# Sums of squares of the head norms: from one fp32 product each to two fp32r products of high and low parts

## The chip, the cores and the metric

The kernel runs on one core of a Trainium2 chip. The metric is the time of one execution on the device in microseconds, lower is better. Inputs and weights lie in HBM when the clock starts, and the output has to be there when it stops.

The engines of the core work side by side, each through its own program in order: PE (matrix products, results into PSUM; its loads of the stationary operand are shown apart as PEld), DVE (vector operations), ACT (activation functions and copies), POOL (GpSimd, here elementwise operations in SBUF and indirect loads) and SP (which issues loads). They wait for one another through semaphores that count up.

## The reference, cut to what matters

One layer on 256 tokens of width 1024: an RMS norm, one wide projection, three branches (attention with 8 heads of 128, a gated delta rule with 8 heads of 128, attention over a memory of 256 rows with 4 heads of 256), gates that mix the branches, an output projection, and then a feed-forward part that picks experts per token from a table of 16384 and sums their rows. The change touches the norms of the heads:

```python
mq = rope(rms_norm(split_heads(mq, MOBA_HEADS), moba_q_norm_g), pos)
mk = rope(rms_norm(split_heads(mk, MOBA_HEADS), moba_k_norm_g), pos)
...
dq = l2_norm(split_heads(dq, DN_HEADS)) * (DN_HEAD_DIM ** -0.5)
dk = l2_norm(split_heads(dk, DN_HEADS))
```

Each norm needs, per head and token, the sum of the squares over the 128 elements of the head: 256 tokens of q and 256 of k, so 512 sums for the attention norm and 512 for the delta rule's.

## The kernel before, in words

**Layout.** Activations are kept transposed: the 128 elements of a head lie on the 128 partitions, tokens along the free dimension. A sum over the elements of a head is therefore a sum over partitions, and PE makes it as a product with a 128x128 matrix of ones: it leaves the sum on every partition, ready to be multiplied with.

**Weight tiles.** Every large product is made in fp32r from high and low parts, three products for one (high x high, high x low, low x high; `product`, L1472 to L1474). Weights come in tiles of 128x1024 through three slots. For each tile SP loads (`load`), ACT copies the tile into an fp32r high part (`high`, L563), POOL subtracts it from the tile and leaves the fp32r low part (`low`, L932), and PE then makes the tile's eight k-steps of three products. ACT's `high` waits until PE is done with the tile that had the slot before (three tiles earlier). Each of the four engines has the order of all its tiles and of all else written out in its program.

**Stages.** Values of the attention (`mv`, 8 tiles); the lead stage (5 tiles: delta rule k, q, v and attention q, k of head 0); values of the memory (`kv`, 8 tiles, in which PE also makes head 0's sums of squares, after tiles 0 and 1, and its decay sums after tile 3); the loop over heads 0 to 6 and a last head 7, in which PE works on the attention and the delta rule of head h while it fills the time between the dependent steps with k-steps of the five lead tiles of head h+1 and the three gate tiles of head h; the memory heads; the branch products; the output; the routing and the experts.

**One head on PE** (`head(h)`): the products of the keys, the scores, then seven levels of a triangular inverse (each two groups of small fp32 products with DVE's copies and subtractions between), k-steps put in after each group (`fill`). Behind the last level: `dn_sums(h + 1)` (L1587 to L1589), the first solve (L1658), 2 k-steps, the cross product (L1661), 2 k-steps, `att_sums(h + 1)` (L1591 to L1593), the second solve (L1666), `decay_sums(h + 1)` (L1595 to L1599), 2 k-steps, the output of the delta rule (L1671, L1672) and the remaining 17 of 64 k-steps. The lead tiles are the first 40 k-steps; 41 are made before `dn_sums`.

**One head on ACT** (`head(h)`), from the level steps on: `silu(h + 1)` (the activation of the convolved q, k and v, and the square of q and k, L590, event `dn_sq`), `high` of the eighth tile, `evacuate_att(h + 1)` (the square of the attention's q and k out of PSUM, L595, event `att_sq`), `inverse_roots(h + 1)` (logarithm of each sum, L600 and L602, then the exponentials of minus a half, L604 and L606), `decays(h + 1)` (L622), copies of the finished output, of z and of the first gate (L566), `high` of the next head's first tile, and so on.

**One head on POOL** (`head(h)`): low parts of tiles 1 to 7 with the masks of the inverse (L947) among them, then `mask_decays(h + 1)` (L936, waits for ACT's decays), then the low part of the next head's first tile.

**DVE** in a head: the steps between PE's small products, then `rotate(h + 1)` (the rotary embedding, L1106 to L1111, waits for `att_sq`) and `normed(h + 1)` (L1116, L1119).

Of the kernel before, what the change touches and what calls it, by code (L numbers as in the profile page):

```python
# [8 lines left out]
F32R = mybir.dt.float32r  # L9
# [101 lines left out]
def hybrid_layer(nc, cst_d, where, x_d, mem_d, rows, w_in, in_tiles, a_log, dt_bias, ffn_g, w_kv, kv_tiles, branch_tiles, w_out,  # L111
                 w_q, keys1, keys2, peer_uv, out_d):
    with ExitStack() as ctx:
        def sb(name, shape, dt=F32):
            return ctx.enter_context(nc.sbuf_tensor(name, shape, dt))
# [14 lines left out]
        def region(name, first, end):  # L130
            starts_at.append(first)
            parts_of.append(sb(name, [P, end - first]))
# [3 lines left out]
            pass  # L136
        region("branch_part", AT_BRANCH, AT_Z)
        region("front", AT_Z, AT_SCRATCH)
        region("scratch", AT_SCRATCH, AT_REST)
        with nc.sbuf_tensor("branch_hi", [P, WHOLE], F32R) as branch_hi:  # L140
            pass
# [27 lines left out]
        def carve(n):  # L169
            a = taken[0]  # L170
            taken[0] += n
            assert taken[0] <= ARENA, taken[0]
            return words(a, n)

        def at(a):
            taken[0] = a
# [27 lines left out]
        ffn_cols = small[:, 300:300 + KT]  # L204
        sq2, std2, rstd2 = small[:, 260:262], small[:, 262:264], small[:, 264:266]
        wba_t = sb("wba", [P, KT, 16])


        xin = carve(2 * NC * D).rearrange("p (s n) -> p s n", s=2 * NC)
# [19 lines left out]


        HT = 2 * T
        sqm = carve(HT)
        rp1 = carve(HT)
        rp2 = carve(HT)
# [1 line left out]
        sm = carve(384)  # L236
        pr = carve(384)
        BT = carve(LEVELS * T).rearrange("p (s n) -> p s n", s=LEVELS)
        mqk = carve(2 * HT)
        mqk4 = mqk.rearrange("p (a i t) -> p a i t", a=2, i=2)  # L240
        msq = carve(2 * HT)
        sqd = carve(HT)
        mx = carve(8)
        assert taken[0] <= AT_REST, taken[0]
        at(AT_REST)
        pT = carve(384)
        vtok = carve(T)
# [15 lines left out]


        mv = BT[:, 0:2, :].rearrange("p s n -> p (s n)")
        at(AT_SCRATCH)
        mstd = carve(HT)
        mpr = carve(HT)
        mpT = carve(HT)
# [145 lines left out]
        for n in ("att_sq", "att_gain", "att_ss", "att_std", "rope_cos", "rope_sin", "rope_sum",  # L415
                  "att_rstd", "att_qk", "scores", "masked", "maxes", "negmax", "probs", "psums", "z_silu", "dn_scaled",
                  "br_first", "br_prod", "br_sum", "sig", "x1_ready", "x1_done", "gdots",
                  "pnorm", "vtok_kept", "p_turned", "pT_ready",
                  "conv0", "conv0v", "mv_kept", "taps", "conv3", "silu", "dn_sq", "dn_ss", "dn_std", "dn_rstd", "dn_kq",
                  "Gm_ready", "gdiff", "decay", "decay_masked", "dv_turned", "kq_dots0", "kq_dots1",  # L420
                  "LT_ready", "AT_ready", "B_made", "lvlY", "lvlYc", "lvlZ", "lvlX",
                  "att_out", "dn_out", "dv_kept", "sol0", "vp0", "cross", "w1_ready", "sol1", "vn_ready"):
            ev(n)
# [118 lines left out]
        def _(act):  # L542
# [43 lines left out]
            def silu(h):  # L586
                on(act, "conv3", h)
                act.activation(sl[:, :, :], cv[:, :, :], ACT.Silu).then_inc(names["silu"].sem, 1)
                on(act, "silu", h)
                act.activation(sqd, sl[:, 0:2, :].rearrange("p i t -> p (i t)"), ACT.Square).then_inc(names["dn_sq"].sem, 1)  # L590

            def evacuate_att(h, kind, i):

                act.wait_ge(tiles_done, made(*kind, i))
                act.activation(sqm, ps[:, 0, :], ACT.Square).then_inc(names["att_sq"].sem, 1)  # L595

            def inverse_roots(h):

# [62 lines left out]
                high("mv", 0, k)  # L661
            act.wait_ge(d_cols, 1)
            act.wait_ge(s_cst, 32)
            for i in range(2):
                high("lead", 0, i)
            act.wait_ge(tiles_done, made("mv", 0, 7))
# [260 lines left out]
        @block.gpsimd  # L927
        def _(pool):
            def low(kind, it, i):

                pool.wait_ge(hi_ready, made(kind, it, i))
                pool.tensor_tensor(halves[i % 3][:, 1], raw[i % 3], halves[i % 3][:, 0], ALU.subtract).then_inc(lo_ready, 1)  # L932

            def mask_decays(h):
                on(pool, "decay", h)
                pool.tensor_tensor(Dm, Dm, upto, ALU.mult).then_inc(names["decay_masked"].sem, 1)  # L936

            def head(h, last=False):
                tile = lambda i: of_head(h, i)

                low(*tile(1))
                on(pool, "LT_ready", h)
                lt2 = LT.rearrange("p (t j) -> p t j", j=P)[:, 0:3:2, :]
                for s in range(LEVELS):
                    if s == 3:
                        low(*tile(2))
                    pool.tensor_tensor(BT[:, s, :].rearrange("p (c j) -> p c j", c=NC), lt2,  # L947
                                       levels[:, s, None, :].to_broadcast([P, NC, P]), ALU.mult).then_inc(names["B_made"].sem, 1)
                for i in range(3, 7 if last else 8):
                    low(*tile(i))  # L950
                if not last:
                    mask_decays(h + 1)
                low(*of_head(h + 1, 0))

            pool.memset(zero, 0.0).then_inc(s_zero, 1)
            for k in range(3):
                low("mv", 0, k)
            pool.wait_ge(lo_ready, made("mv", 0, 7))
            for i in range(5):
                low("lead", 0, i)  # L960
            for k in range(7):
                low("kv", 0, k)
            mask_decays(0)
            low("kv", 0, 7)
            low("head", 0, 0)
            with pool.Fori(0, HEADS - 2) as h:
                head(h)
            head(HEADS - 2)
            head(HEADS - 1, True)
            for i in range(1, 8):  # L970
                low("mem", 0, i)
            for m in range(1, MEM_HEADS - 1):
                for i in range(8):
                    low("mem", m, i)
            for i in range(4):
                low("mlast", 0, i)
            for i in range(16):
                low("branch", 0, i)


            def gather(c, k):
                pool.indirect_dma_start(rows_uv[k % RING], None, peer_uv,  # L982
                                        bass.IndirectOffsetOnAxis(ap=idx[c][:, k:k + 1], axis=0)).then_inc(s_row[k % RING], 16)

            def unit_pool(n, c):

                on(pool, "idx_ready", n)
                pool.sem_inc(t_pool, 1)
                for k in range(TOPK):
                    pool.wait_ge(names["vrow"].sem, n * TOPK + (k + 1 + PRIME - RING))  # L990
                    pool.sem_inc(t_pool, 1)
                    gather(c, k)

            on(pool, "idx_ready", 0)
            for k in range(TOPK):
                if k == RING - 3:
                    pool.wait_ge(names["gdots"].sem, 2 * NC)
                if k >= RING:
                    pool.wait_ge(names["vrow"].sem, k + 1 + PRIME - RING)
                gather(0, k)  # L1000
            unit_pool(1, 1)
            with pool.Fori(1, PHEADS) as h:
                unit_pool(h * NC, 0)
                unit_pool(h * NC + 1, 1)

        @block.vector
        def _(dve):
# [176 lines left out]
            for part in ("conv0", "conv0v"):  # L1184
                for back in (1, 2, 3):
                    convolve(0, part, back)
            convolved(0)
            rotate(0)
            dve.wait_ge(s_gate, 9)
            dve.tensor_tensor(yb, yb, yc, ALU.add).then_inc(s_gate, 1)  # L1190
# [233 lines left out]
        def _(pe):  # L1424
            def done(name):
                return names[name].sem
# [158 lines left out]
                return fill  # L1585

            def dn_sums(h):  # L1587
                on(pe, "dn_sq", h)
                pe.matmul(ps[:, 1, :], ones, sqd, start=True, stop=True).then_inc(done("dn_ss"), 1)  # L1589

            def att_sums(h):  # L1591
                on(pe, "att_sq", h)
                pe.matmul(ps[:, 2, :], ones, sqm, start=True, stop=True).then_inc(done("att_ss"), 1)  # L1593

            def decay_sums(h):  # L1595
                on(pe, "Gm_ready", h)
# [4 lines left out]
            def head(h, last=False):  # L1601
# [50 lines left out]
                    ins.then_inc(done("lvlZ"), 1)  # L1652
                    fill(FILLS[3])

                if not last:
                    dn_sums(h + 1)
                on(pe, "lvlX", h * LEVELS + (LEVELS - 1))
                pe.matmul(ps[:, 4, 0:P], XT[:, 0:P], dv[:, 0:P], start=True, stop=True).then_inc(done("sol0"), 1)  # L1658
                fill(FILLS[4])
# [1 line left out]
                pe.matmul(ps[:, 3, 0:P], LT[:, P:T], vp[:, 0:P], start=True, stop=True).then_inc(done("cross"), 1)  # L1661
                fill(FILLS[4])
                if not last:
                    att_sums(h + 1)
                on(pe, "w1_ready", h)
                pe.matmul(ps[:, 4, 0:P], XT[:, P:T], w1, start=True, stop=True).then_inc(done("sol1"), 1)  # L1666
                if not last:
                    decay_sums(h + 1)
                fill(FILLS[4])
                on(pe, "vn_ready", h)  # L1670
                pe.matmul(ps[:, 4, 0:T], vn[:, 0:P], AT[:, 0:T], start=True, stop=False, skip_group_check=True)  # L1671
                pe.matmul(ps[:, 4, P:T], vn[:, P:T], AT[:, T:384], start=False, stop=True,  # L1672
# [22 lines left out]
            pe.wait_ge(dv_kept, 2)  # L1695
            for k in range(KT):
                values("kv", k, (3, 4, 6, 7), mem2)
                if k == 0:
                    dn_sums(0)
                if k == 1:  # L1700
                    att_sums(0)
                if k == 3:
                    decay_sums(0)
# [213 lines left out]
```

## Time and profile before

| | us |
|---|---|
| three runs, median | 1257.22 |
| three runs, lowest and highest | 1256.98, 1259.14 |
| the profiled execution, its time | 1255.68 |
| the profiled execution, span from first to last instruction | 1253.9 |

| engine | busy us of the span | share | instructions |
|---|---|---|---|
| PE | 1107.0 | 88% | 5405 |
| DVE | 702.7 | 56% | 1691 |
| POOL | 613.3 | 49% | 448 |
| ACT | 522.1 | 42% | 1036 |

Times in the rows below are microseconds from the start of the span, unless they are marked ns. PE's products are pipelined: the start of a record is measured, its end modelled, so two records in a row overlap, and what a product holds PE for is read from the distance between starts. An fp32 product leaves two records, an fp32r product one; its operands are shown as f32 in both cases. "idle before" is the time that the engine stood still before an instruction, with what released it.

### The profile page before, as it was taken

The numbers are of one execution on the slowest core, as the hardware profiler recorded it, in microseconds if no ns is written. First come the engines' busy times: TensorE is split into PE (matmuls) and PEld (weight loads), VectorE is DVE, ScalarE is ACT, GpSimd is POOL, SyncE is SP. The second block draws the span as 40 slices with busy tenths as digits, with TensorE's granted clock in tenths as the row PEclk, the third lists the DMA queues.
The fourth block names the chain that finished last, engine by engine and source line by source line (L and its number), as shares of the span: only waits on it lengthen the run. The fifth ranks groups of instructions, "written<-read, shape, count | busy, mean of one in ns | idle before, by whom it ended". The sixth has DMA issues, their size and how long they took to land.

```text
span 1253.9 us, 17339 instructions
## 1 busy us (share of the span) xinstructions
PE 1107.0 (88%) x5405; PEld 762.4 (61%) x5405; DVE 702.7 (56%) x1691; ACT 522.1 (42%) x1036; POOL 613.3 (49%) x448
## 2 busy tenths in 40 slices
PE   8989999999999999999878797797887978877776
PEld 5869999999998999985434253253432524322222
DVE  4535555554542333225766766676666776677554
ACT  4555556565566777512332233322333232321211
POOL 2376776567664766742234334343353433443431
PEclk9999999999999999999999999999999999999999
DMA  7353232233333433865799999999999999999996
GB/s 259 119 168 115 93 128 100 100 117 100 118 102 117 135 135 115 320 259 218 294 422 397 422 411 413 422 407 423 422 414 422 418 422 422 411 422 422 422 421 284
DMA packets 61014, 355.23 MB, mean 283 GB/s; under 512 B 7983, under 2 KB 8494, under 8 KB 27054
## 3 DMA queue, kind: packets, MB, share of 16 engines
q0 software_dynamic: 36864, 268.45, 52.0%
q1 hardware_dynamic: 24110, 86.27, 19.8%
q8 instruction: 22, 0.36, 0.1%
q14 instruction: 18, 0.15, 0.0%
HBM read 353.65 MB, written 1.05 MB: 283 GB/s over the span
## 4 chain that ended last, share of the span: by engine, by line
PE 56%; DMA 28%; issue 7%; ACT 3%; DVE 3%; POOL 3%; DVEq 0%; POOLq 0%; ACTq 0%; SPq 0%
DMA top<-peer_uv_dram,route 24%; PE ps L1821 12%; PE ps L1472 8%; PE ps L1473 8%; PE ps L1474 8%; PE ps L1784 4%; DMA front<-peer_uv_dram,route 2%; PE ps L1769 2%; PE ps L1632 2%; POOL split L932 2%; PE ps L1651 2%; PE ps L1650 2%; DMA front<-branch_tiles_dram 1%; ACT top L877 1%; ACT split L563 1%
## 5 line engine op out<-in xcount | busy, mean ns | idle before, releaser
L932 POOL TENSOR_TENSOR split<-front,split 128x1024 fp32r<-128x1024 f32 x123 | 297.6, 2432 | 174.1 <-ACT split L563 173.7
L1821 PE MATMUL ps<-top 128*128 128x512 f32 x640 | 301.2, 610 | 90.3 <-ACT top L877 90.2
L982 POOL DMA_INDIRECT top<-peer_uv_dram,route x160 | 165.4, 1034 | 255.2 <-PE ps L1821 246.2
L1821 PEld LDWEIGHTS ps<-top 128*128 128x128 f32 x640 | 116.7, 192 | 261.3 <-ACT top L877 150.5
L1331 DVE CUSTOM_DVE_ANT_0 top<-top,scratch 128x1024 f32<-128x1024 f32 x160 | 196.0, 1225 | 141.6 <-DMA top<-peer_uv_dram,route 141.6
L1472 PE MATMUL ps<-split 128*128 128x256 f32 (+1 forms) x768 | 241.2, 314 | 6.6 <-POOL split L932 3.4
L1473 PE MATMUL ps<-split 128*128 128x256 f32 (+1 forms) x768 | 224.3, 292 | 0.0
L1474 PE MATMUL ps<-split 128*128 128x256 f32 (+1 forms) x768 | 224.3, 292 | 0.0
L877 ACT ACTIVATE top<-cst,route 128x128 f32<-128x128 f32 x256 | 88.8, 394 | 273.1 <-DVE route L1339 270.6
L563 ACT ACTIVATE split<-front 128x1024 fp32r<-128x1024 f32 x128 | 133.4, 1057 | 135.0 <-PE ps L1474 108.4
L1472 PEld LDWEIGHTS ps<-split 128*128 128x128 f32 x768 | 147.0, 191 | 13.7 <-issue 8.5
L1821 PE MATMUL ps<-front,top 128*128 128x512 f32 x256 | 124.7, 610 | 32.7 <-ACT top L877 32.7
L1473 PEld LDWEIGHTS ps<-split 128*128 128x128 f32 x768 | 147.1, 192 | 3.9 <-issue 1.2
L1474 PEld LDWEIGHTS ps<-split 128*128 128x128 f32 x768 | 146.4, 191 | 2.7
L982 POOL DMA_INDIRECT front<-peer_uv_dram,route x64 | 66.5, 1040 | 133.4 <-PE ps L1821 90.0
L1821 PEld LDWEIGHTS ps<-front,top 128*128 128x128 f32 x256 | 47.4, 193 | 103.3 <-ACT top L877 52.7
L1331 DVE CUSTOM_DVE_ANT_0 front<-front,scratch 128x1024 f32<-128x1024 f32 x64 | 78.4, 1225 | 34.5 <-DMA front<-peer_uv_dram,route 32.8
L873 ACT ACTIVATE route<-route 128x2 f32<-128x2 f32 x128 | 26.0, 203 | 145.0 <-DVE route L1331 144.8
L1821 PE MATMUL ps<-scratch,top 128*128 128x512 f32 x128 | 61.4, 603 | 0.0
L1784 PE MATMUL ps<-scratch,branch_part 128*128 128x256 f32 (+1 forms) x288 | 58.5, 357 | 2.4 <-DVE scratch L1382 2.4
L1784 PEld LDWEIGHTS ps<-scratch,branch_part 128*128 128x128 f32 x288 | 50.1, 191 | 14.9 <-issue 7.8
L1472 PE MATMUL ps<-branch_hi,split 128*128 128x256 f32 x192 | 54.8, 285 | 2.3 <-POOL split L932 2.3
(266 smaller groups left out, 1600.0 us busy)
## 6 DMA issues: line engine op xcount, KB each, us to landing
front<-in_tiles_dram SPq DMA_DIRECT2D x80, 512.0 KB, 3.3
front<-branch_tiles_dram SPq DMA_DIRECT2D x24, 512.0 KB, 4.2
front<-in_w_in_dram SPq DMA_DIRECT2D x8, 512.0 KB, 4.3
front<-in_w_mem_kv_dram SPq DMA_DIRECT2D x8, 512.0 KB, 3.7
front<-kv_tiles_dram SPq DMA_DIRECT2D x8, 512.0 KB, 3.7
top<-in_w_out_dram SPq DMA_DIRECT2D x8, 512.0 KB, 6.1
rest<-peer_w_q_by_head_dram SPq DMA_DIRECT2D x3, 1024.0 KB, 8.9
gate_part<-peer_w_q_by_head_dram SPq DMA_DIRECT2D x3, 1024.0 KB, 16.2
```

What stands on the lines that cost most here:

```text
L563: act.activation(halves[i % 3][:, 0], raw[i % 3], ACT.Copy).then_inc(hi_ready, 1)
L873: act.activation(gelu[c][:, a:b], acts[c][:, a:b], ACT.Gelu_apprx_tanh).then_inc(names["gelu"].sem, 1)
L877: act.activation(diag[:, k % 8, :], ident, ACT.Copy, scale=coef[c][:, k:k + 1]).then_inc(names["diag"].sem, 1)
L932: pool.tensor_tensor(halves[i % 3][:, 1], raw[i % 3], halves[i % 3][:, 0], ALU.subtract).then_inc(lo_ready, 1)
L982: pool.indirect_dma_start(rows_uv[k % RING], None, peer_uv, bass.IndirectOffsetOnAxis(ap=idx[c][:, k:k + 1], axis=0)).then_inc(s_row[k % R ...
L1331: dve.tensor_tensor_reduce(out=row, in0=row, in1=h2[:, c, :], scale=1.0, scalar=0.0, op0=ALU.mult, op1=ALU.add, accum_out=acts[c][:, k:k + ...
L1472: pe.matmul(dst, lhs[0], rhs[0], start=first, stop=False)
L1473: pe.matmul(dst, lhs[0], rhs[1], start=False, stop=False)
L1474: return pe.matmul(dst, lhs[1], rhs[0], start=False, stop=last)
L1632: ins = pe.matmul(ps[:, 4, a:b], BT[:, s, a:b], X[:, a:b], start=True, stop=True)
L1784: ins = pe.matmul(ps[:, 6 + i, a:b], wq[par][:, k, i * P:(i + 1) * P], h2T[:, k, a:b], start=(k == 0), stop=(k == KT - 1))
L1821: ins = pe.matmul(ps[:, 2 * c + half, :], diag[:, k % 8, :], rows_uv[k % RING][:, D + half * 512:D + (half + 1) * 512], start=False, stop= ...
```

## The change

Both sums of squares are made as two fp32r products, of a high and a low part of the squares, with a matrix of ones in fp32r (`ones_r`, made once by ACT). ACT makes each square twice, once in fp32 (as before) and once in fp32r, which is the high part. The low part is the difference of the two: for heads 1 to 7 POOL makes it, in `head(h)` behind the low part of the last tile and ahead of `mask_decays`; for head 0 DVE makes it, ahead of `rotate(0)`. The products wait for the new events `dn_lo` and `att_lo` instead of `dn_sq` and `att_sq`. PE's order changes too: `dn_sums(h + 1)` moves from ahead of the first solve to where `att_sums(h + 1)` stood, and `att_sums(h + 1)` behind the decay sums and two more k-steps; in the memory values, each of head 0's sums moves one tile later. The four parts lie in a tensor `squares` over the start of the scratch region, for which some other tensors there change places; DVE's `rotate` still waits for `att_sq`, which the second of ACT's squares now signals.

```diff
+        ones_r = sb("ones_r", [P, P], F32R)
...
+        dn_sq2, att_sq2 = ([squares[:, (2 * f + i) * HT:(2 * f + i + 1) * HT] for f in range(2)] for i in range(2))
...
-                act.activation(sqd, sl[:, 0:2, :].rearrange("p i t -> p (i t)"), ACT.Square).then_inc(names["dn_sq"].sem, 1)
+                keys_ = sl[:, 0:2, :].rearrange("p i t -> p (i t)")
+                act.activation(sqd, keys_, ACT.Square)
+                act.activation(dn_sq2[0], keys_, ACT.Square).then_inc(names["dn_sq"].sem, 1)
...
-                act.activation(sqm, ps[:, 0, :], ACT.Square).then_inc(names["att_sq"].sem, 1)
+                act.activation(sqm, ps[:, 0, :], ACT.Square)
+                act.activation(att_sq2[0], ps[:, 0, :], ACT.Square).then_inc(names["att_sq"].sem, 1)
...
+            act.activation(ones_r[:, :], ones, ACT.Copy)
             for i in range(2):
                 high("lead", 0, i)
...
                 for i in range(3, 7 if last else 8):
                     low(*tile(i))
                 if not last:
+                    on(pool, "dn_sq", h + 1)
+                    pool.tensor_tensor(dn_sq2[1], sqd, dn_sq2[0], ALU.subtract).then_inc(names["dn_lo"].sem, 1)
+                    on(pool, "att_sq", h + 1)
+                    pool.tensor_tensor(att_sq2[1], sqm, att_sq2[0], ALU.subtract).then_inc(names["att_lo"].sem, 1)
                     mask_decays(h + 1)
...
             convolved(0)
+            on(dve, "dn_sq", 0)
+            dve.tensor_tensor(dn_sq2[1], sqd, dn_sq2[0], ALU.subtract).then_inc(done("dn_lo"), 1)
+            on(dve, "att_sq", 0)
+            dve.tensor_tensor(att_sq2[1], sqm, att_sq2[0], ALU.subtract).then_inc(done("att_lo"), 1)
             rotate(0)
...
             def dn_sums(h):
-                on(pe, "dn_sq", h)
-                pe.matmul(ps[:, 1, :], ones, sqd, start=True, stop=True).then_inc(done("dn_ss"), 1)
+                on(pe, "dn_lo", h)
+                pe.matmul(ps[:, 1, :], ones_r[:, :], dn_sq2[0], start=True, stop=False)
+                pe.matmul(ps[:, 1, :], ones_r[:, :], dn_sq2[1], start=False, stop=True).then_inc(done("dn_ss"), 1)
...
             def att_sums(h):
-                on(pe, "att_sq", h)
-                pe.matmul(ps[:, 2, :], ones, sqm, start=True, stop=True).then_inc(done("att_ss"), 1)
+                on(pe, "att_lo", h)
+                pe.matmul(ps[:, 2, :], ones_r[:, :], att_sq2[0], start=True, stop=False)
+                pe.matmul(ps[:, 2, :], ones_r[:, :], att_sq2[1], start=False, stop=True).then_inc(done("att_ss"), 1)
...
-                if not last:
-                    dn_sums(h + 1)
                 on(pe, "lvlX", h * LEVELS + (LEVELS - 1))
...
                 fill(FILLS[4])
                 if not last:
-                    att_sums(h + 1)
+                    dn_sums(h + 1)
                 on(pe, "w1_ready", h)
                 pe.matmul(ps[:, 4, 0:P], XT[:, P:T], w1, start=True, stop=True).then_inc(done("sol1"), 1)
                 if not last:
                     decay_sums(h + 1)
                 fill(FILLS[4])
+                if not last:
+                    att_sums(h + 1)
                 on(pe, "vn_ready", h)
...
-                if k == 0:
+                if k == 1:
                     dn_sums(0)
-                if k == 1:
+                if k == 2:
                     att_sums(0)
                 if k == 3:
                     decay_sums(0)
```

## Rows read from the trace of the kernel before

**Rows 1.** Busy time by stretch: length, then PE, PEld, DVE, ACT, POOL, clock, DMA.

```profile
168.37:206.96 38.59, 38.59 (x302) 36.60 (x300) 20.25 (x47) 22.85 (x38) 25.26 (x17) 1.00 0.32 109
```

**Rows 2.** List in order of time, PE, head 2: start, length, engine, line, operation.

```profile
194.78 1.02 PE L1589 MATMUL ps<-scratch,cst 128*128 128x512 f32 x2
195.65 0.38 PE L1658 MATMUL ps<-rest 128*128 128x128 f32 x2
...
197.52 1.02 PE L1593 MATMUL ps<-scratch,cst 128*128 128x512 f32 x2
198.38 0.38 PE L1666 MATMUL ps<-rest 128*128 128x128 f32 x2
...
206.96 1.02 PE L1607 MATMUL ps<-rest 128*128 128x512 f32 x2
```

**Rows 3.** The same list of POOL, head 2; in brackets the idle time before.

```profile
195.76 2.38 POOL L932 TENSOR_TENSOR split<-front,split 128x1024 fp32r<-128x1024 f32 x1 [2.41 <-ACT split L563]
202.19 1.26 POOL L936 TENSOR_TENSOR rest<-rest,cst 128x384 f32<-128x384 f32 x1 [4.05 <-ACT rest L622]
206.04 2.37 POOL L932 TENSOR_TENSOR split<-front,split 128x1024 fp32r<-128x1024 f32 x1 [2.59 <-ACT split L563]
```

**Rows 4.** The same list of ACT, head 2.

```profile
193.38 0.63 ACT L590 ACTIVATE scratch<-rest 128x512 f32<-128x512 f32 x1
194.62 1.06 ACT L563 ACTIVATE split<-front 128x1024 fp32r<-128x1024 f32 x1 [0.61 <-PE ps L1474]
...
198.58 0.69 ACT L602 ACTIVATE scratch<-ps,cst 128x512 f32<-128x512 f32 x1 [0.41 <-PE ps L1593]
...
202.01 0.38 ACT L566 ACTIVATE branch_part<-ps 128x256 f32 x1
204.36 0.38 ACT L566 ACTIVATE front<-ps 128x256 f32 x1 [1.97 <-PE ps L1474]
```

**Rows 5.** Groups of POOL's instructions by shape, 50 to 380 us: busy, mean ns.

```profile
L932 POOL TENSOR_TENSOR split<-front,split 128x1024 fp32r<-128x1024 f32 x74 | 176.4, 2392 | 79.2 <-ACT split L563 79.0
L947 POOL TENSOR_TENSOR scratch<-rest,cst 128x256 f32<-128x256 f32 x56 | 40.9, 764 | 0.0
```

**Rows 6.** List in order of time, PE, in the values of the memory.

```profile
64.61 0.47 PE L1472 MATMUL ps<-split 128*128 128x512 f32 x1 [1.58 <-POOL split L932]
...
66.51 0.39 PE L1474 MATMUL ps<-split 128*128 128x512 f32 x1
...
67.42 1.02 PE L1589 MATMUL ps<-scratch,cst 128*128 128x512 f32 x2
...
88.97 0.39 PE L1474 MATMUL ps<-split 128*128 128x512 f32 x1
```

**Rows 7.** List in order of time, ACT, in the values of the memory.

```profile
68.48 0.69 ACT L692 ACTIVATE rest<-ps,cst 128x512 f32<-128x512 f32 x1 [0.46 <-PE ps L1589]
69.06 1.05 ACT L563 ACTIVATE split<-front 128x1024 fp32r<-128x1024 f32 x1
72.11 0.69 ACT L695 ACTIVATE scratch<-ps,cst 128x512 f32<-128x512 f32 x1 [1.99 <-PE ps L1593]
...
74.70 1.28 ACT L700 ACT_TABLE_LOAD   x1
...
77.06 1.04 ACT L563 ACTIVATE split<-front 128x1024 fp32r<-128x1024 f32 x1
```

**Rows 8.** List in order of time, POOL, in the values of the memory.

```profile
70.19 2.46 POOL L932 TENSOR_TENSOR split<-front,split 128x1024 fp32r<-128x1024 f32 x1 [0.32 <-ACT split L563]
...
82.90 1.01 POOL L936 TENSOR_TENSOR rest<-rest,cst 128x384 f32<-128x384 f32 x1
```

**Rows 9.** List in order of time, PE, in the expert stage, with idle times.

```profile
767.31 3.70 PE L1821 MATMUL ps<-top 128*128 128x512 f32 x8 [1.90 <-ACT top L877]
...
848.63 5.40 PE L1821 MATMUL ps<-top 128*128 128x512 f32 x8 [2.83 <-ACT top L877]
```

**Rows 10.** Busy time by stretch in the expert stage, columns as in rows 1.

```profile
850.00:852.00 2.00, 2.00 (x3) 0.68 (x2) 1.10 (x1) 0.00 (x0) 0.00 (x0) 0.50 0.98 414
```

More of the change, by code:

```diff
@@ L138, in hybrid_layer @@
         region("front", AT_Z, AT_SCRATCH)
+        with nc.sbuf_tensor("squares", [P, 8 * T], F32R) as squares:
+            pass
         region("scratch", AT_SCRATCH, AT_REST)
@@ L231, in hybrid_layer @@
         HT = 2 * T
+        mqk = carve(2 * HT)
+        mqk4 = mqk.rearrange("p (a i t) -> p a i t", a=2, i=2)
+        msq = carve(2 * HT)
         sqm = carve(HT)
@@ L238, in hybrid_layer @@
         BT = carve(LEVELS * T).rearrange("p (s n) -> p s n", s=LEVELS)
-        mqk = carve(2 * HT)
-        mqk4 = mqk.rearrange("p (a i t) -> p a i t", a=2, i=2)
-        msq = carve(2 * HT)
         sqd = carve(HT)
@@ L265, in hybrid_layer @@
         mv = BT[:, 0:2, :].rearrange("p s n -> p (s n)")
-        at(AT_SCRATCH)
+        at(AT_SCRATCH + 4 * HT)
         mstd = carve(HT)
@@ L418, in hybrid_layer @@
                   "pnorm", "vtok_kept", "p_turned", "pT_ready",
-                  "conv0", "conv0v", "mv_kept", "taps", "conv3", "silu", "dn_sq", "dn_ss", "dn_std", "dn_rstd", "dn_kq",
+                  "conv0", "conv0v", "mv_kept", "taps", "conv3", "silu", "dn_sq", "dn_ss", "dn_std", "dn_rstd", "dn_kq", "dn_lo", "att_lo",
                   "Gm_ready", "gdiff", "decay", "decay_masked", "dv_turned", "kq_dots0", "kq_dots1",
```

## The prediction

> **What bounds the kernel now.** I read the page first: its busy shares (PE 88%) and its 40 slices say where PE is full, and the head of the chain that ended last says that PE carries 56% of it. Then the busy times by stretch: one head of the hybrid layer is a stretch of 38.59 us in which PE is never idle and its granted clock is 1.00 [rows 1]; all seven full heads give the same row to 0.01 us. The other three engines are busy 20 to 25 us of it. So in the heads every microsecond that PE works less is a gain, and every microsecond that PE waits is a loss: there is no PE idle time to absorb either. Then the time-ordered lists of PE, POOL and ACT around the two sums of squares in one head (the product for head 3, issued in head 2), because the change adds a POOL instruction between ACT's squares and PE's product, and only the order in POOL's queue says when that instruction can run. Then the same lists in the stage of the memory values, where head 0's sums stand. Last the idle times of PE and the granted clock behind them.
>
> **What is removed.** An fp32 product of 128x512 holds PE for 0.87 us, from the start of L1589 to that of L1658; L1593 to L1666 is 0.86 [rows 2]. Two per head: 1.73.
>
> **What is added on PE.** Two fp32r products of 128x512 for each. The trace has such products: L1472 to L1474 in the memory values, of which four start within 0.91 us, 0.2275 each [rows 6]. Four per head: 0.91. PE work falls by 0.82 us per head. If nothing waited, that would be 7 x 0.82 + 0.82 for head 0 = 6.6 us gained.
>
> **What is added on ACT.** A second square for each norm; a square of 128x512 from SBUF is 0.63 us [rows 4], and I price both at 0.6. In a head the first falls into ACT's idle 0.61 before it turns to the eighth tile at 194.62 [rows 4], which waits for PE and not for ACT: nothing. The second follows the square of the attention heads, and ACT later idled for PE anyway (0.41 at 198.58). The copy of the ones, once, lies in the lead stage where ACT is idle for microseconds; it costs nothing there, and less than the 0.63 of the wider square if that idle time were gone.
>
> **What is added on POOL, and where the wait goes.** This decides. In POOL's program the two subtractions stand behind the loop over all tiles of the head, so behind the low part of the eighth tile (index 7). That one starts at 195.76 and takes 2.38: POOL is free at 198.14 [rows 3]. It can't start sooner: ACT's high part of the tile runs from 194.62 to 195.68, released by PE's last product of tile 4, whose slot it takes [rows 4]. The subtraction has 512 columns; a 256-column one takes 764 ns and a 1024-column one 2392 ns [rows 5], so on the line between them 764 + 1628/3 = 1.31 us. Bounds: 0.76, as if it cost no more than 256 columns, and 2.39. dn_lo is made at 198.14 + 1.31 = 199.45. A hand-over between engines takes about 0.1 (ACT's end 195.68, POOL's start 195.76), so PE can begin dn_sums at 199.53.
>
> When does PE get there? Before, dn_sums stood at 194.78. Between it and att_sums lay the first solve, two k-steps, the cross product and two k-steps: from 195.65 to 197.52, 1.87 us [rows 2]. After, exactly these come first: PE arrives at 194.78 + 1.87 = 196.65. It waits 199.53 - 196.65 = 2.88 us. PE works in order, so behind dn_sums wait the second solve, the decay sums, att_sums, the delta rule's output, 17 k-steps and then the next head.
>
> Is the wait taken back later in the head? att_lo ends at 199.45 + 1.31 = 200.76, and PE reaches att_sums at 199.53 + 0.46 + 1.88 (second solve, decay sums, two k-steps: estimate from 0.22 + 0.87 + 0.72 by the spacing around them, with 0.07 for changes of form) = 201.87: no second wait. ACT's logarithm of it starts at 202.5 instead of 198.58; from it to the end of the copy after the decays are 3.8 us (198.58 to 202.01 + 0.37), so ACT is free at 206.3. The tile that it waits for next comes 2.6 us before the end of the head (204.36 against 206.96 [rows 2, 4]), now near 206.4. ACT's cover shrinks from 2 us to about 0.1, but is not gone; POOL's mask of the decays, before at 202.19, moves to about 206.2 and is done before the low part that followed at 206.04 and would now start near 208.1 [rows 3]. If ACT were 1 us later, that 1 us would, less some 0.5 us of slack at the first tile of the next head, be paid in each of the heads.
>
> Net per head: +2.88 - 0.82 = +2.06, seven times: **+14.4**. With the subtraction's bounds 0.76 and 2.39 the net is 1.51 to 3.14, 10.6 to 22.0 in all.
>
> **Head 0, in the memory values.** Here DVE makes the low parts early, but dn_sums moves from behind the first tile to behind the second, att_sums by one tile too, and ACT's queue has the logarithm of each sum ahead of the high part of a later tile. Forward: ACT's second square makes the first tile 0.5 later (PE 64.61 to 65.1). Two tiles of 12 products are 5.46: 70.6, then dn_sums, 0.46: 71.05. ACT gets it 0.19 later (before: 67.42 + 0.87 to 68.48) at 71.24, not at 68.48; the fourth tile's high part goes from 69.06 to 71.82, POOL's low part with it, to 72.95 + 2.4, and PE can start that tile at 75.5, while it arrives at 71.05 + 2.73 + 0.46 = 74.2: a wait of 1.3. att_sums ends near 74.2, so the second logarithm goes from 72.11 to 74.4, and the table load behind the fifth high part from 74.70 to 77.0; that tile's low part runs from 77.1 to 79.5. The sixth high part comes 2.36 after the table load (74.70 to 77.06), at 79.4, so POOL is at it from 80.5 to 82.9; the seventh follows to 85.3, the mask (1.01) to 86.3, the eighth to 88.7. PE's last tile then ends at 88.8 + 2.73 = 91.6, before at 88.97 + 0.23 = 89.2 [rows 6 to 8]. **+2.4**; bounds 0 (ACT catches up) and 4.8 (one more low part late).
>
> **The clock.** PE has no wait in the heads now; the change puts one of 2.9 us (about 2.75 of it shown as idle, since ends are modelled 0.17 later) into each. Behind the heads three idle times of PE were 2.83 us and longer (the last of them at 848.63), and behind all three the granted clock was at 0.50, the lower of its two levels, 1.2 GHz; of fifteen idle times of 1.5 to 1.98 us one was followed by it. Eight fp32 records behind the 2.83 took 5.40 us, behind an idle 1.90 3.70: **1.7 us** for a fall [rows 9, 10]. By the Trainium skill, page "TensorE: Matmul & The Clock Gate", section "HAM oscillation — how this bites in real kernels", a kernel whose loop waits for data once per pass can drop to the half clock in every pass. By that rule it would be seven falls, 11.9 us; the trace agrees for its three longest idle times, and none of before shows a head. The wait lies 0.1 under the shortest idle time that always fell and 0.8 over the longest that mostly did not, so I take five of seven: **+8.5**, bounds 0 and 11.9.
>
> **Sum.** 14.4 + 2.4 + 8.5 = 25.3. The profiled execution took 1255.68 (span 1253.9 and 1.8 around it): 1281.0. The median shown is 1.5 higher, so **1282.5**; I say 1282. Nothing after the heads gives it back: the later stages start when the heads end, and their loads are issued as tiles come free.
>
> **The rivals.**
> 1. The wait as above with three or more falls of the clock, 1257.2 + 16.8 + 5.1 to 11.9: 1279 to 1286. Chance 0.56.
> 2. The wait without them (none to two falls): 1274 to 1277, with bounds 1270 to 1278. For: idle times below 2 us mostly left the clock alone, and PE is fuller here than where it fell. Against: 2.83 fell. 0.28.
> 3. A further wait behind it, from ACT's spent cover at the end of the head, or from a subtraction at its upper bound: 1 us and more in each head, 1289 and above. 0.08.
> 4. The other sign: dn_lo is in time. It decides at one place, POOL's free time behind the eighth tile: dn_lo must be there 0.82 us after PE or sooner, at 197.5. Even a subtraction that cost nothing comes at 198.2, so POOL would have to take the tile 2 us earlier, which PE's own release of tile 4 rules out. Without a wait 1250.6. 0.04.
> 5. Within 0.2% (2.5 us): the wait just eats the 6.6. 0.02.
> 6. The change doesn't do what it says: the fp32r product of these parts costs as much as fp32. Then 8 x 1.7 = 14 more: 1296. The fp32r rows speak against it. 0.02.
>
> **From these the numbers.** Predicted: the first case. 1270 is the wait with a cheap subtraction and no fall, 1288 is seven falls with the memory values at half their upper excess; 0.83 of the chance lies between. Less than 0.2% can't be told from no change: faster 0.04, same 0.02, slower 0.94.
>
> **What the profile of the changed kernel would show.** PE idle before dn_sums in each of seven heads, released by POOL's subtraction, 2.7 to 2.9 us; no idle before att_sums; heads of 40.6 us, or 42.3 where the clock row of the head is below 1.00; subtractions near 1.3 us directly behind a low part; PE waits of about 1 us before the fourth tile of the memory values. The prediction is wrong if POOL makes dn_lo before the eighth tile's low part, if a product of the parts takes longer than 0.23, or if heads are at 1.00 throughout (then 1274).

## The result and the profile after

The changed kernel takes 1276.88 us (median of 4 runs, 1274.92 to 1277.73) against 1257.3: ratio 1.015, 95% interval 1.0133 to 1.0168. It is slower, as forecast, by 1.5%; 1282 was 5 us too much, the range of 1270 to 1288 holds, and the time lies in the second case of the prediction (the wait with at most two falls of the clock, 1274 to 1277), not in the first. The profiled execution has a span of 1275.7 us, 21.8 more than before.

PE's waits from 92 to 400 us, so in the heads (what waited, for whom, total, times, longest), of which only the second stood there before:

```profile
PE ps L1605 <- POOL squares L961: 18.0, 7, 2.6
PE ps L1625 <- DVE memv L1214: 1.8, 1, 1.8
PE ps L1650 <- DVE rest L1161: 1.4, 1, 1.4
```

Seven waits of 2.57 us for POOL's first subtraction, one in each head, and none at the second sum (L1610). Head 1 in order of time, which answers to [rows 2]:

```profile
166.76 0.28 PE L1490 MATMUL ps<-split 128*128 128x256 f32 x1
169.62 0.50 PE L1605 MATMUL ps<-squares,ones_r 128*128 128x512 f32 x1 [2.58 <-POOL squares L961]
169.95 0.39 PE L1606 MATMUL ps<-squares,ones_r 128*128 128x512 f32 x1
170.18 0.38 PE L1682 MATMUL ps<-rest 128*128 128x128 f32 x2
...
171.99 0.39 PE L1610 MATMUL ps<-squares,ones_r 128*128 128x512 f32 x1
172.22 0.39 PE L1611 MATMUL ps<-squares,ones_r 128*128 128x512 f32 x1
```

PE is at the first sum 0.12 after the start of 166.76 and starts it at 169.62: 2.74 us by starts. The products themselves are as cheap as forecast: 171.99 to 172.22 is 0.23. POOL and ACT in the same head ([rows 3, 4]):

```profile
165.98 2.36 POOL L940 TENSOR_TENSOR split<-front,split 128x1024 fp32r<-128x1024 f32 x1 [2.41 <-ACT split L567]
168.30 1.26 POOL L961 TENSOR_TENSOR squares<-scratch,squares 128x512 fp32r<-128x512 f32 x1
169.52 1.27 POOL L963 TENSOR_TENSOR squares<-scratch,squares 128x512 fp32r<-128x512 f32 x1
176.25 1.23 POOL L944 TENSOR_TENSOR rest<-rest,cst 128x384 f32<-128x384 f32 x1 [5.46 <-ACT rest L629]
```

```profile
164.14 0.62 ACT L596 ACTIVATE squares<-rest 128x512 fp32r<-128x512 f32 x1
164.85 1.06 ACT L567 ACTIVATE split<-front 128x1024 fp32r<-128x1024 f32 x1
...
170.38 0.69 ACT L607 ACTIVATE rest<-ps,cst 128x512 f32<-128x512 f32 x1 [2.20 <-PE ps L1606]
172.65 0.69 ACT L609 ACTIVATE scratch<-ps,cst 128x512 f32<-128x512 f32 x1 [1.58 <-PE ps L1611]
...
176.61 0.38 ACT L570 ACTIVATE front<-ps 128x256 f32 x1 [0.15 <-PE ps L1490]
```

The squares are complete at 164.76, but POOL idles 2.41 us until ACT has made the high part of the eighth tile, makes its low part, and only then turns to the subtraction. ACT's idle time before the copy of z is down from 1.97 to 0.15, still not the bound.

The heads by stretch, heads 1 and 2 (columns as in [rows 1]):

```profile
138.59:179.21 40.62, 38.04 (x302) 36.63 (x300) 19.54 (x47) 23.88 (x40) 27.64 (x19) 1.00 0.31 103
179.21:221.27 42.06, 39.48 (x302) 37.83 (x300) 19.54 (x47) 23.86 (x40) 27.61 (x19) 0.96 0.29 100
```

Before, head 0 was 38.65 and the others 38.57 to 38.59. The seven are now 42.27, 40.62, 42.06, 40.62, 40.62, 40.62 and 42.01 us. Where the 21.8 us are, from PE's starts in the two profiles:

| term | forecast | measured |
|---|---|---|
| seven heads at full clock, 7 x (40.62 - 38.59) | 14.4 | 14.2 |
| clock falls in the heads (two, 1.4 each) | 8.5 | 2.8 |
| head 0: a DVE wait of 1.4 and what hangs on it | 0 | 1.65 |
| from the lead stage's first product to head 0: 42.99 to 46.67 | 2.4 | 2.2 and 1.5 of a clock fall |
| before the lead stage (start at 48.15 and 49.65) | 0 | 1.5 |
| behind the heads (892.6 and 890.5) | 0 | -2.05 |

The 1.5 at the start is a longer stretch at half clock in the first 33 us, ahead of all that the change touches. The stage behind the heads varies by itself: in five profiles of this study, the expert stage was 635.6 to 642.5 us.

In the values of the memory PE waits 2.1 us at the first tile (1.6 before), 0.95 at the fourth, where the prediction had 1.3, and 0.4 at the sixth:

```profile
66.62 0.77 PE L1488 MATMUL ps<-split 128*128 128x512 f32 x1 [2.10 <-POOL split L940]
...
73.70 0.39 PE L1605 MATMUL ps<-squares,ones_r 128*128 128x512 f32 x1
...
78.50 0.50 PE L1488 MATMUL ps<-split 128*128 128x512 f32 x1 [0.95 <-POOL split L940]
...
85.84 0.50 PE L1488 MATMUL ps<-split 128*128 128x512 f32 x1 [0.40 <-POOL split L940]
```

### The profile page after: what moved, and what is told of

It is laid out like the page before. It is cut to its first block, busy times and chain, and to the rows that moved or that the text cites. A ratio compares the mean times of both kernels' runs of the same rounds, so it can differ in the third digit from the quotient of the medians.

```text
span 1275.7 us, 17372 instructions
## 1 busy us (share of the span) xinstructions
PE 1111.1 (87%) x5405; PEld 767.9 (60%) x5405; DVE 695.2 (54%) x1693; ACT 530.4 (42%) x1053; POOL 634.7 (50%) x462
## 3 DMA queue, kind: packets, MB, share of 16 engines
HBM read 353.65 MB, written 1.05 MB: 278 GB/s over the span
## 4 chain that ended last, share of the span: by engine, by line
PE 39%; DMA 25%; issue 16%; POOL 11%; ACT 3%; DVE 3%; DVEq 0%; POOLq 0%; ACTq 0%; SPq 0%
DMA top<-peer_uv_dram,route 22%; PE ps L1839 12%; POOL split L940 7%; PE ps L1488 5%; PE ps L1489 5%; PE ps L1490 5%; PE ps L1802 4%; DMA front<-peer_uv_dram,route 3%; POOL scratch L955 2%; PE ps L1787 2%; ACT top L885 1%; ACT split L567 1%; POOL squares L961 1%; PE ps L1748 1%; POOL rest L944 1%
## 5 line engine op out<-in xcount | busy, mean ns | idle before, releaser
L1839 PE MATMUL ps<-top 128*128 128x512 f32 x640 | 305.3, 617 | 90.5 <-ACT top L885 90.5
```

The lines of the kernel that those rows point to most:

```text
L1839: ins = pe.matmul(ps[:, 2 * c + half, :], diag[:, k % 8, :], rows_uv[k % RING][:, D + half * 512:D + (half + 1) * 512], start=False, stop= ...
```

## The experiments

My theory: POOL's queue sets the moment of the first sum. Rivals: the added work itself (second squares, products of parts), or the second sum's late place with ACT's chain behind it. Times are medians, with the ratio to the kernel before on the same chip. A head's length is from profiles, by starts of the first product of each head.

**POOL's first subtraction ahead of the eighth tile.**

```diff
-                for i in range(3, 7 if last else 8):
+                for i in range(3, 7):
                     low(*tile(i))
                 if not last:
                     on(pool, "dn_sq", h + 1)
                     pool.tensor_tensor(dn_sq2[1], sqd, dn_sq2[0], ALU.subtract).then_inc(names["dn_lo"].sem, 1)
+                    low(*tile(7))
                     on(pool, "att_sq", h + 1)
```

> Only POOL's order differs from the changed kernel: the first subtraction stands ahead of the low part of the eighth tile, in POOL's idle time before it. If the place in POOL's queue is the cause, PE's wait of 2.6 us before the first sum is gone in all seven heads; the second subtraction still stands behind the eighth tile, ends near 199.5 on the clock of the kernel before, and PE reaches the second sum at 198.9, so a new wait of 0.6 to 0.7 us stands there. Heads of 38.5 us, no fall of the clock in them, 1258 to 1262 us in all (head 0's stage still costs 2.4 to 3.7). If the second squares, the longer way to the sums or the fp32r products themselves cost the time, heads stay above 40 us and the time above 1270.

Measured: 1260.46, ratio 1.0016 (0.9993 to 1.0039); heads of 38.5 us at a clock of 1.00. The wait at the first sum is gone, and one at the second stands in its place, 0.43 us in each head where 0.6 to 0.7 was expected:

```profile
PE ps L1611 <- POOL squares L964: 3.0, 7, 0.4
```

All of the added work is still there, so it is the order of two instructions in POOL's queue that cost 2.1 us per head.

**No low parts.**

```diff
-                    on(pool, "dn_sq", h + 1)
-                    pool.tensor_tensor(dn_sq2[1], sqd, dn_sq2[0], ALU.subtract).then_inc(names["dn_lo"].sem, 1)
-                    on(pool, "att_sq", h + 1)
-                    pool.tensor_tensor(att_sq2[1], sqm, att_sq2[0], ALU.subtract).then_inc(names["att_lo"].sem, 1)
...
-                on(pe, "dn_lo", h)
+                on(pe, "dn_sq", h)
...
-                pe.matmul(ps[:, 1, :], ones_r[:, :], dn_sq2[1], start=False, stop=True).then_inc(done("dn_ss"), 1)
+                pe.matmul(ps[:, 1, :], ones_r[:, :], dn_sq2[0], start=False, stop=True).then_inc(done("dn_ss"), 1)
```

> The low parts are left out: neither POOL nor DVE subtracts, PE makes the product with the high part twice in the same places and waits for ACT's squares alone. PE's and ACT's work is that of the changed kernel. If the wait for POOL is the whole loss in the heads, a head is 38.59 - 0.82 = 37.8 us, seven give 5.7 us, and the time is 1253 to 1256 (head 0's stage still 2.4 or more later). If the second squares or the moved sums cost time by themselves, heads stay above 38.6 and the time above 1260.

Measured: 1256.31, ratio 0.9985 (0.9968 to 1.0002), just above the 1253 to 1256 expected. Heads 1 to 6 are 37.77 to 37.81 us, 0.8 under the kernel before: PE's gain is real and as large as forecast, and neither the second squares nor the late places of the sums cost anything in a head. Head 0 was 39.45; the reason is in the last section.

**Head 0's sums back.**

```diff
-                if k == 1:
+                if k == 0:
                     dn_sums(0)
-                if k == 2:
+                if k == 1:
                     att_sums(0)
```

> The changed kernel with head 0's two sums back behind the first and the second tile of the memory values; the heads are as changed. If the move by one tile delays ACT's queue and through it the low parts, 2 to 3 us of the 3.7 that this stage lost come back, PE's waits before the fourth to sixth tile go, and the time is 1273 to 1275. If the stage lost by the second square and a fall of the clock alone, less than 1 us comes back: 1276 or more.

Measured: 1276.65, ratio 1.015 (1.0117 to 1.0183). The time misses the 1273 to 1275 expected: it is that of the changed kernel and doesn't resolve 2 us. The profile does: from the lead stage's first product to head 0 are 43.46 us, where the changed kernel had 45.18 in a profile without a fall of the clock in this stage, and 42.99 before the change. So 1.7 of the 2.2 us come from the sums' move. 0.5 is left; the second square ahead of the first tile's high part is the first suspect and is tested below.

**Both sums of the heads at their old places.**

```diff
+                if not last:
+                    dn_sums(h + 1)
                 on(pe, "lvlX", h * LEVELS + (LEVELS - 1))
...
                 if not last:
-                    dn_sums(h + 1)
+                    att_sums(h + 1)
                 on(pe, "w1_ready", h)
...
-                if not last:
-                    att_sums(h + 1)
                 on(pe, "vn_ready", h)
```

> The changed kernel with both sums of the heads where the kernel before has them, so that PE comes to the first 1.87 us earlier; POOL's order is as changed. If POOL sets the moment, the wait grows by 1.87 us in each head to 4.5, seven heads give 13 us more, and with a fall of the clock in all seven, at 1.4 us each, 7 us more again: 1288 to 1298. If the loss comes from the second sum's late place and ACT's chain behind it, this is faster than the changed kernel: under 1275.

Measured: 1304.55, ratio 1.0369 (1.0326 to 1.0412), 6.5 us above the range expected:

```profile
PE ps L1605 <- POOL squares L961: 31.0, 7, 4.4
```

4.43 per head against 2.57: 1.86 more, for 1.87 that PE comes sooner. The moment is POOL's. All seven heads had a fall of the clock (0.92 to 0.96 over the head) and took 44.0 to 44.9. At full clock they would be 40.62 + 1.86 = 42.5, so the falls cost about 2.0 in a head and not the 1.4 expected, which is why the time is above the range. The rival of the late second sum is out: with it early, the kernel is slower, and the second experiment has it late in heads of 37.8.

**POOL's subtractions cut to a quarter.**

```diff
-                    pool.tensor_tensor(dn_sq2[1], sqd, dn_sq2[0], ALU.subtract).then_inc(names["dn_lo"].sem, 1)
+                    pool.tensor_tensor(dn_sq2[1][:, 0:P], sqd[:, 0:P], dn_sq2[0][:, 0:P], ALU.subtract).then_inc(names["dn_lo"].sem, 1)
...
-                    pool.tensor_tensor(att_sq2[1], sqm, att_sq2[0], ALU.subtract).then_inc(names["att_lo"].sem, 1)
+                    pool.tensor_tensor(att_sq2[1][:, 0:P], sqm[:, 0:P], att_sq2[0][:, 0:P], ALU.subtract).then_inc(names["att_lo"].sem, 1)
```

> The changed kernel with POOL's subtractions cut to 128 of the 512 columns; the low parts of the others are left out. By the rows at 256, 384 and 512 columns a subtraction of 128 is 0.4 to 0.5 us, so dn_lo comes 0.8 earlier. If the place in the queue holds most of the wait, PE still waits 1.7 to 1.8 us in each head, heads are 39.8, longer than the 38.59 before. If the length of the subtraction were the cause, the wait would fall to below 0.9 and heads to 38.9 or less.

One run: 1272.41; heads at full clock 39.83 us, and two heads with a fall of the clock (41.4). The subtraction takes 452 ns, and

```profile
PE ps L1605 <- POOL squares L961: 12.4, 7, 1.8
```

The subtraction is 0.81 us shorter (1.26 to 0.45) and the wait 0.80 (2.57 to 1.77): under a third of the wait goes with that cut, and what is left stands behind the eighth tile's low part.

**The changed kernel again, and with a busy wait.** The first, beside the others:

> The changed kernel again, so that the other kernels of this round have it beside them on one chip: 1274 to 1279 us, heads of 40.62 us, and one or more heads of about 42.0 with a granted clock below 1.00.

Measured: 1278.13, ratio 1.0162 (1.013 to 1.0194); six heads of 40.6 and one of 42.06. Then idle products in the wait:

```diff
-                on(pe, "dn_lo", h)
+                on(pe, "dn_sq", h)
+                if not isinstance(h, int) or h > 0:
+                    for _ in range(10):
+                        pe.matmul(ps[:, 1, :], ones_r[:, :], dn_sq2[0], start=True, stop=True)
+                on(pe, "dn_lo", h)
```

> The changed kernel with ten idle products (2.3 us) put into PE's wait before the first sum of heads 1 to 7; their results are overwritten. The wait for POOL stays, PE's idle time falls to 0.3 us. If the idle time is what lets the clock fall, all seven heads are 40.6 us at a clock of 1.00, and the time is that of the changed kernel less 1.4 us for each fall that it had in the heads: 1272 to 1275. If the clock falls for another reason, heads of 42 stay. If the idle products delay the sums, all heads are longer than 40.7.

Measured: 1272.17, ratio 1.0116 (1.0084 to 1.0148). Seven heads of 40.65 to 40.71, all at a clock of 1.00, idle 0.29 us each: the wait costs the same, and no fall is left. None in seven could be chance, as only 5 of 21 such waits were followed by a fall where PE was idle in them; but the profiles of the six kernels without the wait (before and five of the experiments) and that of the first experiment, with its 0.43 us, have no fall in any of their 49 heads either. So in the heads the lower clock came only behind PE's idle time in this wait. The medians lie 6 us apart, and the falls are the smaller part of it: of 5.9 us between the two profiles 3.35 lie ahead of head 0, where the repeat has a stretch at half clock (6.8 us from 24.9 on) and this kernel none, 1.05 in the heads and 1.5 behind them.

**All three places mended.** POOL as in the first experiment, head 0's sums as in the third, and

```diff
-                if not last:
-                    att_sums(h + 1)
                 on(pe, "vn_ready", h)
...
                           skip_group_check=True).then_inc(done("dn_out"), 1)
+                if not last:
+                    att_sums(h + 1)
                 fill(200)
```

> The changed kernel with three things moved: POOL's first subtraction ahead of the low part of the eighth tile, the second sum of each head behind the delta rule's output (0.65 us later, against a wait of 0.43 seen with the first alone), head 0's sums back behind the first and second tile of the memory values. If places in the queues are the whole loss, no wait before either sum is left, heads are 38.59 - 0.82 = 37.8 us, head 0 starts 0.5 later than before, and the time is 5 us under the kernel before: 1252, ratio 0.996. If the second sum so late makes ACT's chain the bound, heads stay at 38.5 or above and PE waits at the start of the next head.

Measured: 1255.39, ratio 0.9974 (0.9959 to 0.999): faster than both kernels, though by 3.4 us against the kernel before and not the 5 expected. No wait before either sum, heads of 37.9, head 0 43.48 us behind the lead stage's first product.

**And the second square of head 0 later.**

```diff
                 act.activation(sqd, keys_, ACT.Square)
+                if isinstance(h, int) and h == 0:
+                    high("kv", 0, 0)
                 act.activation(dn_sq2[0], keys_, ACT.Square).then_inc(names["dn_sq"].sem, 1)
...
             silu(0)
-            high("kv", 0, 0)
             high("kv", 0, 1)
```

> As the kernel with all three moved, and in head 0 ACT makes the high part of the first tile of the memory values before the second square. If that square is what is left of the loss in this stage (0.5 us from the lead stage to head 0), it goes: 43.0 us from the first product of the lead stage to head 0, as before the change, less what the cheaper sums give there; in all 0.5 us under that kernel.

Measured: 1255.07, ratio 0.9973 (0.9956 to 0.9991): no gain over the kernel above. The memory values start 0.5 earlier (16.46 us behind the lead stage's start, not 16.96), but the stage is as much longer (27.02 for 26.52), so head 0 is again 43.48 behind. A miss: the 0.5 is not held by that square alone. The traces show what else is late. Ahead of the fifth tile's high part ACT makes head 0's decay terms (`log_decays`), before and here:

```profile
72.94 0.51 ACT L611 ACTIVATE rest<-cst,small 128x256 f32<-128x256 f32 x1
```

```profile
73.11 0.51 ACT L620 ACTIVATE rest<-cst,small 128x256 f32<-128x256 f32 x1 [1.44 <-DVE small L1210]
```

From the lead stage's first product that is 24.8 before, and 25.3 here and in the kernel above: 0.5 later, and released by DVE, whose program now has the two subtractions ahead of that step. No run takes this wait away, so it is read from the traces and not tested.

**DVE makes the low parts.**

```diff
+                if not last:
+                    on(dve, "dn_sq", h + 1)
+                    dve.tensor_tensor(dn_sq2[1], sqd, dn_sq2[0], ALU.subtract).then_inc(done("dn_lo"), 1)
                 on(dve, "sol0", h)
...
+                if not last:
+                    on(dve, "att_sq", h + 1)
+                    dve.tensor_tensor(att_sq2[1], sqm, att_sq2[0], ALU.subtract).then_inc(done("att_lo"), 1)
                 on(dve, "sol1", h)
```

(POOL's two subtractions go.)

> The changed kernel with DVE in place of POOL for the low parts of heads 1 to 7: the first ahead of the first solve's copy, the second ahead of the second solve's. DVE is idle there. The first takes 0.65; the second comes while POOL is at the low part of the eighth tile and, if DVE is held until POOL is done as in head 0, takes 2 us, ending near PE's arrival at the second sum. Heads of 37.8 to 38.1 us and no wait over 0.3; with head 0's stage still 2.2 or more later, 1252 to 1257. If the squares on ACT are late rather than POOL, PE waits here too.

Measured: 1253.22, ratio 0.9964 (0.9946 to 0.9982); heads of 37.8, no wait at the sums. DVE's subtractions, first and second in the heads (ns min/median/max):

```profile
L1183 DVE TENSOR_TENSOR squares<-scratch,squares x7: 692/693/693, 119.7 to 346.4; 128x512 fp32r<-128x512 f32 x7
L1191 DVE TENSOR_TENSOR squares<-scratch,squares x7: 1996/1999/2001, 121.8 to 348.6; 128x512 fp32r<-128x512 f32 x7
```

The same operation takes 0.69 alone and 2.0 while POOL is at the eighth tile's low part; in head 0, DVE and POOL:

```profile
121.79 2.00 DVE L1191 TENSOR_TENSOR squares<-scratch,squares 128x512 fp32r<-128x512 f32 x1 [0.26 <-ACT squares L602]
```

```profile
120.86 2.38 POOL L940 TENSOR_TENSOR split<-front,split 128x1024 fp32r<-128x1024 f32 x1 [2.41 <-ACT split L567]
```

With head 0's sums back as well (the diff of the third experiment on this one):

> The kernel with DVE's low parts and head 0's sums back behind the first and second tile of the memory values. Heads stay at 37.8 us; from the first product of the lead stage to head 0 43.5 instead of 45.1. 1250 to 1254 us, 4 to 7 under the kernel before, the ratio 0.995. If head 0's second sum then waits for DVE, held up by POOL, less than 1 us of the 1.7 comes back.

Measured: 1254.6, ratio 0.9966 (0.9954 to 0.9978), above the 1250 to 1254 expected. From the lead stage's first product to head 0 are 43.44 us, not 45.11; in the time this doesn't show against the kernel above.

## Why the prediction was right, point by point

**The case.** The sign, the range and the wait were right, but the case that I held most likely (0.56, three or more falls of the clock) is not the one that came: it was the second, with a chance of 0.28.

**The wait in the heads** was right in place, cause and size: 2.88 us forecast, 2.74 by starts, in all seven heads (as idle time 2.75 forecast, 2.57 shown). The subtraction was put at 1.31 and took 1.26. Net 2.06 per head forecast, 2.03 measured. The first, fourth and fifth experiments show the cause: the loss goes with the order in POOL's queue, grows one for one as PE comes sooner, and shrinks only by what the subtraction is shortened.

**PE's gain** of 0.82 per head is there: 0.8 in heads without the wait. All seven heads together take 270.15 us in the kernel before, and 266.20, 265.41, 267.06 and 264.64 in the second, "all three", "square later" and DVE experiments, 3.1 to 5.5 us less, with head 0's DVE wait in the second and the "square later" one. What a reader of the diff expects was thus not wrong but hidden behind a wait 3 times its size.

**No second wait**: right. ACT's cover was forecast to shrink to 0.1 and shrank to 0.15.

**Head 0's stage**: +2.4 forecast, 2.2 without a fall of the clock. The third experiment shows the mechanism, the logarithms in ACT's queue ahead of high parts, for 1.7 of it. The last 0.5 I put down to the second square at the first tile; the "square later" experiment shows that moving it alone gives nothing, and the traces put the rest at ACT's wait for DVE, untested.

**The clock** is the term that was mis-sized. I counted five falls of 1.7 us in the heads, 8.5; the heads of the profile had two of 1.4, 2.8. I had gone by idle times behind the heads, where the three of 2.83 us and more were all followed by the lower clock. In the heads 5 of 21 waits of 2.6 us were (the changed kernel, its repeat, the third experiment), 2 of 7 of 1.8 us, and all 7 of 4.4 us. So three rows from another stage were no measure for the heads: over the 13 traces, idle times of 2.5 to 2.9 us behind the heads were followed by the lower clock within 2 us in 13 of 16 cases. What sets the two stages apart isn't shown. The Trainium skill, page "TensorE: Matmul & The Clock Gate", section "HAM oscillation — how this bites in real kernels", describes a loop that waits 3 to 5 us for data in each pass and drops to the lower clock in every one. The trace agrees at 4.4 us; the 2.6 us of the changed kernel lie under those 3 to 5 us, and most of them were not followed by it.

**The size of the error** is in part luck. In the profile the clock in the heads was 5.7 too high; against it stand terms that I had at nothing: 1.65 in head 0 (from DVE, the last section) and 1.5 for a fall of the clock in the memory values. The 1.5 ahead of the lead stage and the 2.05 behind the heads lie in stages that the change doesn't touch, and nearly cancel.

**Two slips in the working.** Head 0 of the kernel before was 0.06 us longer than the other six, so not all seven rows were alike to 0.01. In the sixth rival, 8 x 1.7 leaves out the 0.82 us per head that the sum had already taken off; it is some 20 us, 1302.

## What to carry to other kernels

Moving work from a full engine to one with idle time pays only if the receiving engine's queue is free at the moment the result is wanted: look up what stands ahead of the new instruction in its program and when that ends, not how idle the engine is on average. POOL was idle 2.4 us right before the tile that held the subtraction back, and swapping the two gave back all but 0.4 us of the wait. A move that shortens the work and adds a wait is best tried with the wait's cause taken away, so that the gain and the loss are seen apart. And a rate read in one stage (here, how often an idle time is followed by the lower clock) holds for that stage: in another it was 5 of 21 instead of 13 of 16.

## What the runs showed of the hardware that I had not expected

A near tie of DVE and POOL costs PE 1.4 us in head 0, or nothing. There DVE's first step of the inverse and POOL's low part start within 0.02 us of each other. Before, DVE and POOL:

```profile
95.89 0.41 DVE L1147 TENSOR_TENSOR rest<-cst,scratch 128x256 f32<-128x256 f32 x1
```

```profile
95.91 2.65 POOL L932 TENSOR_TENSOR split<-front,split 128x1024 fp32r<-128x1024 f32 x1
```

After:

```profile
101.08 2.68 DVE L1159 TENSOR_TENSOR rest<-cst,scratch 128x256 f32<-128x256 f32 x1
```

```profile
101.09 2.40 POOL L940 TENSOR_TENSOR split<-front,split 128x1024 fp32r<-128x1024 f32 x1
```

In the repeat of the changed kernel:

```profile
99.34 0.41 DVE L1159 TENSOR_TENSOR rest<-cst,scratch 128x256 f32<-128x256 f32 x1
```

```profile
99.36 2.66 POOL L940 TENSOR_TENSOR split<-front,split 128x1024 fp32r<-128x1024 f32 x1
```

The same DVE operation takes 0.41 and 2.68 us, and the changed kernel shows both, so the 1.65 us of its profile is not a fixed cost of the change. By the Trainium skill, page "SBUF — State Buffer", section "Who interferes with whom", a DVE instruction with two inputs in SBUF and a GpSimd instruction that reads SBUF share a read interface that one of them holds to its end, and the order of issue decides which waits. The traces agree in that one of the two is held: POOL's low part is 0.25 longer where DVE's step was short (2.65 against 2.40), and DVE's long step ends 0.27 behind POOL's. The order itself they don't show: DVE's record starts first in all three. The second experiment and the "square later" one had the same long head 0 (1.6 to 1.7 us over their other heads), the others not.
